# Opening of an attention stage: who computes the first low part, who clears, and in which order values are stored and fill is issued

**Trace summary.** One profiled execution on the slowest core, in us unless ns is written; L12 is line 12 of the kernel. 1 busy time (PEld: TensorE's weight loads), 2 busy tenths in 40 slices (PEclk: granted clock), 3 DMA queues, 4 the chain that ended last, 5 costly groups with the idle time before them and its releaser, 6 DMA issues.

```text
span 952.4 us, 13833 instructions
## 1 busy us (share of the span) xinstructions
PE 928.7 (98%) x5547; PEld 780.3 (82%) x5547; DVE 515.3 (54%) x769; ACT 325.5 (34%) x740; POOL 215.6 (23%) x130
## 2 busy tenths in 40 slices
PE   6899999999999999999999999999999999999998
PEld 6788889778878788888888888888888888888886
DVE  4976899688987345544043274133335774334322
ACT  7852122487886322122721101132224730120000
POOL 0003414420010222221334222201121137762000
PEclk9999999999999999999999999999999999999999
DMA  9952503510221121111213435312115664435331
GB/s 315 299 148 69 152 3 111 147 45 19 62 51 40 53 65 47 45 44 45 89 56 111 138 106 165 95 34 63 56 46 195 241 234 145 135 111 181 107 89 66
DMA packets 122698, 100.55 MB, mean 106 GB/s; under 512 B 18088, under 2 KB 104705, under 8 KB 122379
## 3 DMA queue, kind: packets, MB, share of 16 engines
q1 hardware_dynamic: 92330, 76.07, 26.7%
q10 hardware_dynamic: 30304, 23.60, 8.2%
HBM read 73.44 MB, written 24.12 MB: 102 GB/s over the span
## 4 chain that ended last, share of the span: by engine, by line
PE 80%; DVE 12%; SPq 2%; DMA 2%; ACT 2%; issue 2%; POOLq 0%; DVEq 0%; ACTq 0%
PE psum L845 51%; PE psum L272 4%; PE psum L273 4%; PE psum L274 4%; PE psum L281 4%; DVE gacc L544 3%; PE psum L1093 3%; DVE stick L1192 2%; DVE sq L720 2%; PE psum L1430 1%; SPq L345 1%; PE psum L1062 1%; DVE ss L722 1%; DMA adag<-in_ada_w 1%; PE psum L1064 1%
## 5 line engine op out<-in xcount | busy, mean ns | idle before, releaser
L845 PE MATMUL psum<-hhi,w3hl 128*128 128x512 f32 x1120 | 368.2, 398 | 2.1 <-POOL w3hl L834 1.0
L845 PEld LDWEIGHTS psum<-hhi,w3hl 128*128 128x128 f32 x1120 | 211.1, 188 | 46.0 <-issue 2.8
L845 PE MATMUL psum<-hlo,w3hl 128*128 128x512 f32 x560 | 218.9, 391 | 0.0
L834 POOL TENSOR_TENSOR w3hl<-w3raw,w3hl 128x1024 fp32r<-128x1024 f32 x43 | 103.9, 2417 | 454.7 <-DVE w3hl L827 454.7
L845 PEld LDWEIGHTS psum<-hlo,w3hl 128*128 128x128 f32 x560 | 105.8, 189 | 19.7
L1192 DVE TENSOR_TENSOR_SCAN stick<-stick,floor 128x1024 f32<-128x1024 f32 (+7 forms) x64 | 89.3, 1441 | 14.8 <-ACT stick L1140 14.5
L845 PE MATMUL psum<-ohi,w3hl 128*128 128x512 f32 x256 | 79.0, 389 | 0.0
L929 ACT COPY zst<-psum 128x512 f32<-128x512 f32 x44 | 25.9, 589 | 126.1 <-PE psum L845 123.6
L680 PE MATMUL psum<-w,hhi 128*128 128x512 f32 x192 | 67.7, 397 | 0.6 <-ACT rows L704 0.6
L827 DVE CAST w3hl<-w3raw 128x1024 fp32r<-128x1024 f32 x43 | 30.3, 704 | 64.1 <-DMA w3raw<-in_w_in 39.8
L845 PEld LDWEIGHTS psum<-ohi,w3hl 128*128 128x128 f32 x256 | 48.1, 188 | 10.0
(11 more groups left out here) (228 smaller groups left out, 1592.1 us busy)
## 6 DMA issues: line engine op xcount, KB each, us to landing
z_scratch<-zst ACTq DMA_DIRECT2D x44, 256.0 KB, 2.3
w3raw<-in_w_in ACTq DMA_DIRECT2D x20, 512.0 KB, 4.3
ada<-in_ada_w SPq DMA_DIRECT2D x16, 512.0 KB, 7.4
w3raw<-in_w_in SPq DMA_DIRECT2D x16, 512.0 KB, 4.1
sg<-z_scratch SPq DMA_DIRECT2D x8, 1024.0 KB, 7.2
xrow<-in_x SPq DMA_DIRECT2D x4, 1024.0 KB, 6.1
w1raw<-in_w_in SPq DMA_DIRECT2D x4, 1024.0 KB, 7.2
adag<-in_ada_w SPq DMA_DIRECT2D x8, 512.0 KB, 4.1
```

The source lines that it names most:

```text
L834: nc.gpsimd.tensor_tensor(lo, w3raw[:], cast(hi), ALU.subtract).then_inc(w3_lo, 1)
L845: t = nc.tensor.matmul(out_, a[:, kt, :], moving[b][:, kt, 512 * half:512 * half + 512], start=(ends[0] and kt == k0 and m == 0), stop=(en ...
```

**Timings so far.**

| | value |
|---|---|
| time, median of 3 runs | 952.36 us (951.94 to 954.08) |
| the profiled execution | 954.44 us, its span 952.4 us, mean granted TensorE clock 0.998 |
| PE busy | 928.7 us (98% of the span) |
| PE weight loads | 780.3 us (82%), beside the matmuls |
| DVE busy | 515.3 us (54%) |
| ACT busy | 325.5 us (34%) |
| POOL busy | 215.6 us (23%) |
| chain that ended last, by engine | PE 80%, DVE 12%, ACT 2% |

**Task.**

```python
p = h @ w_in            # h (1024, 1024), w_in (1024, 6152)
qa = rms_norm(to_heads(sb_q), sb_q_g); ka = rms_norm(to_heads(sb_k), sb_k_g); va = to_heads(sb_v)
# for each head and each block of 128 queries:
z = einsum('bhqd,bhkd->bhqk', qb, kb) * scale
log_keep = where(valid, log_sigmoid(-z), 0.0)
later = cumsum(log_keep, reverse=True) - log_keep
w = where(valid, exp(log_sigmoid(z) + later), 0.0)
out = einsum('bhqk,bhkd->bhqd', w, vb)
```

**Modification.** POOL's low part of the first fill tile moves from the end of phase 1 to the start of phase 2, behind the barrier. Two clears (a quarter of `qk`, 64 partitions x 2048, and `floor`, 128 x 896) move from POOL to DVE, where they stand ahead of the low parts. The store of the second half of the values is issued ahead of the two copies `second_half`. Of the fill, five pieces instead of eight stand ahead of the scores of step 0, and the others of the first sixteen follow as three in step 0, four in step 1 and four in step 2, instead of eight in step 0.

```diff
@@ pool_1
             join(3)
             low_1(pool, 5)
             join(4)
-            pool.wait_ge(r_mm, (NCH - 2) * ST)
-            split_lo(pool, 0)
@@ attention, fill
-        fill_at = {-1: 8, 0: 8, 65: 2}
+        fill_at = {-1: 5, 0: 3, 1: 4, 2: 4, 65: 2}
         fill_at.update({17 + 3 * j: 1 for j in range(PIECES - 2)})
@@ sp_2
+            store_v(sp, 1)
             for u in range(2):
                 second_half(u)
-            store_v(sp, 1)
             sp.wait_ge(vd_out, 48)
@@ dve_2
+            nc.vector.memset(cast(qk[HD:P, 0, 2]), 0.0).then_inc(c2_ok, 1)
+            nc.vector.memset(floor[:, 0:S - P], 0.0).then_inc(c2_ok, 1)
             for u in range(4):
                 low(u)
             dve.wait_ge(c2_in, 16)
@@ pool_2
         def pool_2(pool):
-            nc.gpsimd.memset(cast(qk[HD:P, 0, 2]), 0.0).then_inc(c2_ok, 1)
-            pool.wait_ge(c2_ok, 1)
-            nc.gpsimd.memset(floor[:, 0:S - P], 0.0).then_inc(c2_ok, 1)
-            pool.wait_ge(c2_ok, 2)
+            split_lo(pool, 0)
             for pair in range(PAIRS):
                 if pair % 2 == 0:
                     pool.wait_ge(v_in[pair // 2], 16)
@@
                                         ALU.subtract).then_inc(dv_ok, 1)
             pool.wait_ge(dv_ok, PAIRS)
+            pool.wait_ge(c2_ok, 2)
             nc.gpsimd.memset(cast(qk[HD:P, 1, 2]), 0.0).then_inc(c2_ok, 1)
```

**Estimate beforehand.** The prediction took PE to bound the kernel where the change acts. It summed 952.4 + 0.2 + 0.4 = 953.0 us, less a few tenths for earlier scans, to 952.8 us, range 951.0 to 954.5.

**Effect.** About level: a run takes 0.15% more time than it did.

| | before | after |
|---|---|---|
| median of 20 executions each | 952.24 us | 953.74 us |
| range | 950.67 to 955.73 us | 952.88 to 956.3 us |
| ratio | | 1.0015, 95% interval 1.0008 to 1.0022 |
| profiled execution, its span | 954.44 us, 952.4 us | 953.71 us, 951.8 us |

The change made the kernel slower by 1.5 us, 0.15%. Timed again in another session, it came out at 1.002 (1.001 to 1.003), 954.3 us against 952.7 us. The two profiled spans stand the other way round: the profiled execution of before, at 954.44 us, lies well above its kernel's median, so a difference of 1.5 us can't be read from two spans. It has to be read from one stage, counted from a common event.

A forecast was written before the change was run, and what follows sets the result against it.

The forecast's parts named there:

- the later fill: In the sum, 0.2 us added for PE's fill, which was put 0.3 to 0.4 us later.
- ACT's late copy: In step 2, just ahead of step 5's sigmoid: about 1 us put between, half may reach the end, 0.4 us in the sum.
- Low part behind the barrier: At PE's fill: PE waits for POOL's low part, so the fill starts 0.3 to 0.4 us later than 173.27 us.
- By the transposes of step 1 PE has had the same work, so it stands there 0 to 0.4 us later: At step 1's transposes: PE's work is the same in either kernel, so it stands 0 to 0.4 us later.
- since PE idles ahead of the fill as before: In the fill: the low clock (0.58) was expected to stay, with PE idle ahead of it as before.
- Clears and an earlier barrier: At the phase start: ACT, DVE and transfers start some 2.1 us earlier; DVE gives part of that to two clears.
- The way to the other side: From 200 to 215 us: earlier scans remove PE's 1.54 us idle, clock recovers sooner, 950.4 us; chance of faster 0.17.

**Why the prediction was right on the side and low on the size.**

The forecast was 952.8 us, 0.4 us slower than before, in a range of 951.0 to 954.5 us that held the time; measured were 1.5 us slower, and in the second session 1.6 us by the medians and 1.9 us (0.2%) by the ratio. The side was right. The sum behind it had 0.2 us for the later fill, 0.4 us for ACT's late copy, and nothing for the fill that was cut from eight pieces to five. The second term was wrong and the missing one was the largest, so that the side came out right is in part luck.

Times "after the first turn" count here from PE's first transpose of the attention phase, and the stage goes from there to DVE's first split of the next phase.

**The main cause.** With five pieces of fill ahead of the scores instead of eight, PE runs out of work before the scores' inputs are ready. In the changed kernel the fill starts 2.83 us after the first turn and five pieces take 3.67 us, but the inputs of the first scores are ready only at 7.80 us: PE waits 1.30 us ahead of the first scores and 0.16 us ahead of the second (1.39 us ahead of the first in another profile). In the kernel before, the inputs came at 8.54 us and eight pieces covered all but 0.28 us. With the old fill put back and nothing else, fill passes into scores without a gap, PE reaches the transposes of step 3 at 24.99 us after the first turn instead of 26.08 us, and the kernel takes 952.9 us (ratio to before 1.000, 0.9992 to 1.0009) against 954.3 us (1.002, 1.001 to 1.003) for the whole change beside it. An earlier timing of the same kernel, 953.48 us and 1.0005 (0.9992 to 1.0018), couldn't tell. The new fill alone in the kernel before makes it slower too: 954.95 us, 1.0027 (1.0013 to 1.0041), with 2.36 us of idle time at the same place.

**Low part behind the barrier: right.** Forecast was PE's fill 0.3 to 0.4 us later. It starts 2.83 us after the first turn in the changed kernel, 2.54 and 2.57 us in two profiles of before: 0.3 us. In two other profiles with the low part ahead of the barrier it started at 1.50 and 2.20 us, since DVE had finished the high part of that tile 1.2 and 0.5 us ahead of the first turn, and not 0.1 us ahead of it. So the move can cost up to 1.3 us; with the low part behind the barrier the fill started at 2.83 or 2.84 us in all seven profiles.

**"By the transposes of step 1 PE has had the same work, so it stands there 0 to 0.4 us later": the step that failed.** The work is the same, the idle time isn't. These transposes start 21.43 us after the first turn, against 20.00 us in a profile of before with the fill at full clock: 1.4 us later. The forecast took the stretch at half clock seen in the profile of before (0.58 from 173.2 to 177.2 us) as a feature of the kernel, "since PE idles ahead of the fill as before". At half clock five pieces take 5.3 us, last until 8.1 us after the first turn and cover the wait: two variants of the changed kernel whose fill met half clock (clears back on POOL, store back behind the copies) show no wait at all ahead of the first scores. Their transposes of step 1 start at 21.47 and 21.49 us, against 21.22 us in the profile of before with half clock in its fill, 0.3 us later, as forecast. So in these two the step held, with the clock that it assumed. At full clock five pieces take 3.7 us and don't cover the wait. The same idle time ahead of the fill (1.28 us in both) was followed by half clock in those two profiles and by full clock in the changed kernel's own. The Trainium skill, in "TensorE: Matmul & The Clock Gate", section "What's actually happening", says that the number of slow matmuls at the start of a kernel differs between runs of the same kernel, since the window in which PE's activity is watched runs free of the kernel. That is said of a kernel's start; in the middle of this one the traces show the like: 0.58 over 173.2 to 177.2 us in one profile of the kernel before, full clock for the fill in another.

**Clears and an earlier barrier: right that they bring nothing by themselves.** The barrier does open earlier: ACT's first high part starts 0.60 us after the first turn, not 2.50 us. DVE gives 2.8 us of that to the clears, and its low parts end at 9.07 us, not 9.44 us. With the old fill kept, low part, clears and store together leave the attention stage at 139.74 us against 139.78 us before, both at full clock. Putting the clears alone back gave 954.38 us (1.0021), the store alone 954.8 us (1.0019): neither brings the time back while the five-piece fill stays.

**The way to the other side didn't open.** The scans did start earlier (10.15 us after the first turn, not 10.90 us at full clock), but PE's idle time from 200 to 215 us stayed (1.57 us, it was 1.54 us), and in both profiles of the changed kernel a stretch at half clock fell near 213 us.

**"ACT's late copy puts 1 us ahead of the sigmoid of step 5, and half reaches the end": wrong.** The copy is where it was said to be, just ahead of that sigmoid. But with this alone in the kernel before (eight pieces first, none in step 0, four in steps 1 and 2) the time is 952.05 us, 0.9992 (0.9983 to 1.0), and from the start of the fill to the transposes of step 3 it takes 22.24 us against 22.53 us. Windows in which ACT is over 80% busy didn't show that a delay on ACT reaches PE. The 0.4 us charged for it was a wrong term that stood in for part of the missing one.

**What the traces account for.** Counted to the transposes of step 3 at full clock, the change costs 26.08 less 25.07, 1.0 us. The fill against the old fill costs 1.1 us, and the other parts give back 0.1 us. It isn't absorbed later: with a stretch at half clock near 213 us in both, the stage takes 141.80 us with the change and 140.52 us with the old fill, 1.3 us apart. Left over to the 1.5 to 1.9 us are 0.2 to 0.9 us, and more if some executions meet half clock in the fill, where no loss was seen (stages of 140.83 and 140.90 us with five pieces first, 141.05 us before). One candidate is the low part: the fill started 2.54 and 2.57 us after the first turn in the two profiles of before, but 1.50 and 2.20 us in two variants with the same placing, so on average the move may cost more than the 0.3 us seen here; the timings with the old fill put back (1.000 and 1.0005) leave room for that. Another is the clock: 25 of 31 executions of the changed kernel had a mean granted clock of 0.996 or less, against 38 of 96 of the kernel before. But among executions above 0.996 the medians are 953.33 us (6) and 951.74 us (58), and among the others 954.47 us (25) and 953.08 us (38), 1.4 to 1.6 us apart at a like clock. So at most a small part of the difference is the number of these stretches; where they fall, the mean clock doesn't tell. Why the changed kernel meets more of these stretches wasn't isolated. One variant stays unexplained: the changed kernel with eight pieces first and the rest in steps 1 and 2 was at 953.2 us, 1.0017 (1.0007 to 1.0026), although neither part costs in the runs that have it singly; its one profile had half clock in the fill and shows nothing that it does worse than a profile of before with such a fill (stage 140.96 and 141.05 us).

**What to carry to other kernels.**

Filler work ahead of a dependent step is worth what it covers: before cutting it, add up its length at full clock and compare it with the time at which the last input of that step is ready (here 2.83 us to its start plus 3.67 us for five pieces, against 7.80 us), not with the length it happened to have in one profile. When a stretch at half clock lies just where the change acts, take a second profile before you build a sum on it. For differences of 0.1%, measure one stage from a common event in several profiles; whole spans differ by more than that from one execution to the next.

**What the runs showed of the hardware.**

A stretch at half clock (granted clock 0.50, about 3.4 us long) costs what the place makes of it. In the old fill it lengthened the stage by 1.27 us (141.05 against 139.78 us), near 213 us by 0.8 us (140.52 against 139.74 us with the old fill), each from one pair of profiles. In the five-piece fill it cost nothing up to the transposes of step 3: 26.12 and 26.15 us after the first turn with it, 26.08 and 26.13 us without, where PE waited 1.3 to 1.4 us instead.

Two copies of 256 KB each took 4.7 and 4.8 us to land when they were issued behind the store of the values (1024 KB), and 3.0 and 3.5 us when the store stood behind them.

With the store issued first, the shifted values land earlier and POOL's subtraction falls beside other scans. DVE's first three scans, of before (second profile), and then of the changed kernel:

```profile
181.93 6.39 DVE L1192 TENSOR_TENSOR_SCAN stick<-stick,floor 128x1024 f32<-128x1024 f32 x3 [1.47 <-ACT stick L1140]
```

```profile
180.27 10.69 DVE L1190 TENSOR_TENSOR_SCAN stick<-stick,floor 128x1024 f32<-128x1024 f32 x3 [1.08 <-ACT stick L1138]
```

POOL's row of the changed kernel beside them:

```profile
181.76 7.32 POOL L1218 TENSOR_TENSOR rows<-vsh,rows 128x1024 f32<-128x1024 f32 x2 [4.25 <-DMA vsh<-v_scratch]
```

The other two subtractions, of the same shape, take 4.75 us at 172.76 us, with no scans beside them. Both engines take longer where they overlap, by 4.3 us for DVE and 2.6 us for POOL. The Trainium skill, in "SBUF — State Buffer", section "Who interferes with whom", says that a DVE instruction with two SBUF inputs contends with a GpSimd instruction that reads SBUF; the rows agree. The stage doesn't show a cost of this: with the store alone put back in the changed kernel the three scans took 6.39 us again, and the stage 140.90 us, against 140.83 us in the variant with the early store that also met half clock in its fill.
